# Sample attention: where in a step a unit's value products and its output's eviction stand

### What is the reference?

```python
def nsa_mixer(h, pos0, cmp_past, slc_past, win_past, w_in, cmp_pe, cmp_w1, cmp_b1, cmp_w2, w_out):
    ...
    kc = compress_blocks(full_cmp[:, :, 0], cmp_pe[0], cmp_w1[0], cmp_b1[0], cmp_w2[0])
    vc = compress_blocks(full_cmp[:, :, 1], cmp_pe[1], cmp_w1[1], cmp_b1[1], cmp_w2[1])
    ...
    o_cmp = jnp.einsum('bghtn,bngd->btghd', p_cmp.astype(vc.dtype), vc)
    ...   # top-k over blocks of 64, then attention over the selected blocks
        return jnp.einsum('bqghk,bqgkd->bqghd', pr.astype(g.dtype), g[..., 1, :])
    ...   # sliding window
        return jnp.einsum('bghqk,bkgd->bqghd', pr.astype(kvs.dtype), kvs[:, :, 1])
    ...
    o = (gates[:, :, 0, :, :, None] * o_cmp + gates[:, :, 1, :, :, None] * o_slc + gates[:, :, 2, :, :, None] * o_win)
```

### Which lines change?

In each step of a sequence the value products of unit a move from ahead of the step's first compression phase to behind it, on TensorE; on VectorE the eviction of unit a moves from ahead of the first phase's work (`along`) to behind it. For unit 0 the eviction stood behind it before. Nothing is added or left out.

```diff
@@ def attend (VectorE)
                     if a + 1 < SU:
                         soft_unit(b, o, a + 1)
-                    if a > 0:
-                        out_unit(b, o, a)
                     for n in range(PER[a]):
                         if more:
                             along(b, o + 1, at + n, following)
+                        if n == 0 and a > 0:
+                            out_unit(b, o, a)
                         if n == 0 and a == 0:
                             dve.wait_ge(p_ready, b * SU + (o * SU + CMPU + 1))
@@ def attend (TensorE)
                     if a + 1 < SU:
                         scores(b, o, a + 1)
-                    output(b, o, a)
                     for n in range(PER[a]):
                         if more:
                             phase(b, o + 1, at + n)
+                        if n == 0:
+                            output(b, o, a)
                         if n == 0 and a + 2 in CHUNK:
                             keys(b, o, a + 2)
```

### What did one profiled run look like?

The page is one execution under the profiler, slowest core; times in us unless marked ns, Lnnn a source line. Parts: engine busy times, 40 slices in busy tenths (PEclk is TensorE's granted clock), DMA queues, the critical chain, the costliest instruction groups (busy, mean ns, idle before and its releaser), DMA issues.

```text
span 3111.2 us, 49543 instructions
## 1 busy us (share of the span) xinstructions
PE 2971.5 (96%) x21493; PEld 2561.9 (82%) x21493; DVE 1159.5 (37%) x2679; ACT 910.6 (29%) x1482; POOL 924.7 (30%) x485
## 2 busy tenths in 40 slices
PE   8999999999999999999996899999999988999998
PEld 8989978499898898997995448787877863798996
DVE  1111145411112411114111668777777752411113
ACT  2111221121121211121202554555555552211120
POOL 3333331133333333342422541111211110233331
PEclk9999999999999999999997999999999998999999
DMA  5223322342232322333322003655555562222331
GB/s 150 84 78 82 97 85 85 95 146 94 78 89 72 95 82 75 84 94 76 85 81 63 28 1 132 222 196 212 194 197 208 203 206 94 68 82 75 83 96 53
DMA packets 283016, 335.99 MB, mean 108 GB/s; under 512 B 47181, under 2 KB 233805, under 8 KB 265000
## 3 DMA queue, kind: packets, MB, share of 16 engines
q1 hardware_dynamic: 260128, 188.15, 21.0%
q0 software_dynamic: 21216, 139.89, 12.7%
q10 hardware_dynamic: 1456, 4.78, 0.4%
HBM read 326.57 MB, written 14.58 MB: 110 GB/s over the span
## 4 chain that ended last, share of the span: by engine, by line
PE 85%; DVE 7%; DMA 3%; ACT 2%; issue 2%; POOL 1%; DVEq 0%; ACTq 0%; POOLq 0%
PE psum L1794 35%; PE psum L1916 5%; PE psum L1917 5%; PE psum L1918 5%; PE psum L1975 5%; PE psum L2133 3%; PE psum L2183 3%; PE psum L2185 2%; PE psum L2184 2%; PE psum L2342 2%; DMA big<-in_cache_l_slc_kv,idx 2%; PE psum L1858 2%; PE psum L1854 2%; PE psum L2322 1%; PE psum L2232 1%
## 5 line engine op out<-in xcount | busy, mean ns | idle before, releaser
L697 POOL TENSOR_TENSOR w_lo<-ring,w_hi 128x2048 fp32r<-128x2048 f32 (+2 forms) x160 | 673.9, 4214 | 1274.2 <-ACT w_hi L872 1274.1
L1794 PE MATMUL psum<-x_hi,w_hi 128*128 128x288 f32 x2688 | 577.0, 296 | 8.1 <-DVE h_both L1286 5.7
L1794 PE MATMUL psum<-x_hi,w_lo 128*128 128x288 f32 x2688 | 576.1, 296 | 0.0
L1794 PE MATMUL psum<-x_lo,w_hi 128*128 128x288 f32 x2688 | 576.1, 296 | 0.0
L1794 PEld LDWEIGHTS psum<-x_hi,w_hi 128*128 128x128 f32 x2688 | 433.6, 189 | 10.5 <-issue 8.1
L1794 PEld LDWEIGHTS psum<-x_hi,w_lo 128*128 128x128 f32 x2688 | 433.9, 189 | 0.0
L1794 PEld LDWEIGHTS psum<-x_lo,w_hi 128*128 128x128 f32 x2688 | 433.7, 189 | 0.0
L872 ACT ACTIVATE w_hi<-ring 128x2048 fp32r<-128x2048 f32 (+2 forms) x160 | 281.0, 1762 | 450.1 <-DMA ring<-in_w_ffn_in 213.9
L1281 DVE TENSOR_TENSOR h_both<-act_tmp,psum 128x576 fp32r<-128x576 f32 x88 | 66.3, 754 | 876.9 <-ACT act_tmp L900 876.9
L2183 PE MATMUL psum<-ch_hi,w_hi 128*128 128x256 f32 x1024 | 308.9, 302 | 6.1 <-issue 3.3
L900 ACT ACTIVATE act_tmp<-psum 128x576 f32<-128x576 f32 x88 | 57.3, 651 | 850.7 <-PE psum L1794 818.6
(11 more groups left out here) (285 smaller groups left out, 4075.5 us busy)
## 6 DMA issues: line engine op xcount, KB each, us to landing
ring<-in_w_ffn_in SPq DMA_DIRECT2D x168, 512.0 KB
ring<-in_w_ffn_out SPq DMA_DIRECT2D x32, 1024.0 KB
extras<-in_cache_l_win_kv SPq DMA_DIRECT2D x8, 1024.0 KB, 6.8
out<-in_cache_l_win_kv SPq DMA_DIRECT2D x8, 1008.0 KB, 7.6
ring<-in_w_ffn_out SPq DMA_DIRECT2D x8, 768.0 KB
ring<-in_w_in_even SPq DMA_DIRECT2D x6, 1024.0 KB
ring<-in_w_in_odd SPq DMA_DIRECT2D x6, 1024.0 KB
ring<-in_w_ffn_out SPq DMA_DIRECT2D x8, 512.0 KB
```

The lines of the kernel that those rows point to most:

```text
L697: ins = pool.tensor_tensor(w_lo[0:r, s, c0:c1], ring[0:r, s, c0:c1], w_hi[0:r, s, c0:c1].bitcast(F32), ALU.subtract)
L1794: last = pe.matmul(out[:, c], lhsT, rhs[:, c * TH:(c + 1) * TH], start=start, stop=stop)
```

### What were the times without the change?

| what | value |
|---|---|
| median of 3 runs | 3113.82 us (3112.66 to 3115.28) |
| profiled execution, its own time | 3112.99 us |
| its span | 3111.2 us, mean granted TensorE clock 0.985 |
| TensorE matmul busy | 2971.5 us (96%) |
| VectorE, ScalarE, GpSimd busy | 1159.5, 910.6, 924.7 us |
| chain that ended last | PE 85%, DVE 7%, DMA 3%, ACT 2%, issue 2% |
| stretch 1850 to 2150 us (sample attention) | PE 286.96 of 300 us, DVE 228.70, ACT 166.85 |

### What happened to the run time?

Run time stayed within half a per cent, up by 0.3%.

The changed kernel takes 3122.43 us (median of 13 runs, 3119.67 to 3126.63) against 3113.75 us before (13 runs, 3108.93 to 3119.17): 8.7 us more, a ratio of 1.003 with a 95% interval from 1.0022 to 1.0038. It is slower by 0.3%, outside the range of 3107 to 3122 us by half a microsecond and on the side that had a chance of 0.24.

What follows compares the result with a forecast made beforehand. TensorE was taken to bound the sample attention, with only its waits to win or lose; -9.5 (copies) + 9.5 (last chunk's gather) + 1.5 (chunks 4 to 7) gave about +1 us: 3115 us, range 3107 to 3122.

Steps and rivals of the forecast that it cites:

- the side that had a chance of 0.24: Whole kernel: slower than before, chance 0.24; within 0.2% had 0.58 and faster by over 0.2% had 0.18.
- The frame: Sample attention: TensorE, busy 287 of 300 us, can win or lose only its waits, since no instruction is added or removed.
- The copies: Value products' waits for ScalarE's copy of the probabilities: 9.3 us in about six sequences removed, 9 to 10 us won.
- The gathers: Gathers into key slots freed by the value products: each issued one phase, 1.47 us, later against the transposes needing it.
- the last chunk: Its gather, queued behind two others, is already late; each wait grows about 1.47 us, 9 to 10 us over six or seven sequences.
- the slack of chunks 4 to 7: Gather slack of 1.52 us against 1.47 lost: should just hold, 0 to 0.1 us each, 0 to 3 us in all.
- VectorE: Eviction and phase work on this engine: no wait expected, as the eviction is short and phase work runs two phases ahead.

### Why was the prediction wrong?

It forecast 3115 us, about 1 us more than before, and the kernel took 3122.43 us against 3113.75 us, 8.7 us more.

**The frame failed.** The prediction held that TensorE, busy all the time, could win or lose only its waits, because no instruction was added. But the order of the same matmuls has a price of its own. A passage from matmuls on 64 or 32 columns of the array (scores, value products) to full-width ones costs 0.15 to 0.20 us, and the change split the one part-width group of a step into two. The undisturbed step went from 5.96 to 6.11 us; in runs with 61 of the 64 gathers left out of both orders, TensorE's busy time over six sequences grew by 9.7 us. The sum had no term for it. The Trainium skill, TensorEngine Tiling (Array Packing), section Key Properties, says that changing the tiling mode drains TensorE. The traces agree for each return to full width, with 0.15 to 0.20 us; between scores and products (64 to 32 columns) and on the way into part width they show no time of its own. The trace of the kernel before had already shown the price: a phase's first matmul right after the products takes 0.32 us for 0.12.

**The copies: right, and larger.** The wait for ScalarE's copies of the probabilities was put at 9.3 us in six sequences, and it vanished: 11.5 us over six, 12.2 for the seven that have phases beside them.

**The gathers: right, and smaller.** A gather starts when the value products have read its slot, so one phase later; this was put at 9 to 10 us for the last chunk, 1.47 us for each wait, and 0 to 3 us for the others, 11 in all. TensorE's wait for gathers grew by 7.3 us over six sequences (8.6 to 15.9), 8.3 for seven. The wait for the last chunk's slot `big` grew by 4.0 us and not by 9; the longer steps probably gave part of the time back, as they did where a column was added to each step. That the slack of chunks 4 to 7 would just hold was about right: where there had been no wait for slot `extras`, there were 3.3 us in four waits.

**VectorE: wrong.** No wait was expected from it, because its phase work runs two phases ahead. Waits for the low parts of the compression's inputs and for the next query set rose from 3.0 to 8.8 us over six sequences. The eviction isn't their cause: moved alone it took these waits down and made the kernel 5.8 us faster (3108.14 us, ratio 0.9978, 0.9967 to 0.9989). The likely reason is that VectorE then idles 0.27 us and not 1.52 for the last products of a sequence. In the full change it idles 1.08 us, because the last products come a phase later and the merge, which VectorE must do before the next query set, waits for them. So the change is a good half and a costly half: with the value products moved too, the kernel took about 14 us more than with the eviction alone (3122.43 against 3108.14 us).

**The sum over six sequences**, from the traces: waits for copies -11.5, for key copies -0.9, for gathers +7.3, for VectorE +5.8, busy time +7.4, together +8.1 against 8.24 measured between the ends of sequences. The busy time holds the passages, about 9 us, less a dip of the granted clock that the kernel before had once more.

**The main cause of the measured outcome** is that the value products' move brings two costs of 7 to 10 us each, the passages and the later gathers, against one gain of 11.5 us. Either alone, with VectorE's waits beside it, would have about cancelled the gain. For the gathers this is shown: with 61 of 64 left out in both orders, six sequences take 513.14 us without the change and 513.33 us with it, and the same to 0.1 us in a second pair of runs. For the passages it is a sum of measured terms and not shown by a run that is free of them, since the run that took one of them away (scores moved behind the phase too) had steps 0.20 us shorter but new waits for low parts, 15.5 us, and came to 3125.35 us.

**What stays open.** Whole runs without gathers still stand 5.7 to 6.1 us apart in the median. In the traces 3.7 and 5.7 us of that, at equal work, fall on the last sequence, whose order is the same in both kernels and whose granted clock was 0.91 and 0.94 in one and 0.80 both times in the other. With gathers the last sequence goes the other way, 60.95 us at 0.91 before and 57.57 us at 0.94 after, 1.9 us less after at equal work. In the other kernels tried the clock there was 0.82 to 0.94. Why it is granted so was not tried. So how much of the 8.7 us a change of clock adds or hides is uncertain by some 3 us or more, and the runs without gathers show what the gathers cost in the six sequences, not in the whole time.

### What carries over to other kernels?

Where TensorE is full, count the passages from part-width to full-width matmuls in its order as work (0.15 to 0.20 us each here), and keep part-width groups together. A buffer's last read that moves later moves the refill too: compare the slack of the transfer with the shift, and expect the wait to shrink when the steps grow for another reason. A change of order on two engines is two changes: tried apart, the eviction's move alone was a gain of 0.2%. And bound the stretch in which the order differs before reading a difference of whole runs: here a stretch that the change does not touch moved by 5.7 us with its granted clock.

### What did the runs show of the hardware?

- A one-column full-width matmul (two records in the trace) takes 0.12 us between full-width matmuls and 0.31 us behind the 64-column scores. With 61 of 64 gathers left out, 56 of them behind the scores cost 17.1 us by the medians; in the traces of six sequences it is 0.25 us each.
- The passage costs 0.20 us where a phase follows (0.32 for 0.12) and 0.15 us where the key transposes follow (1.02 for 0.87). Undisturbed steps of 5.96 us (one passage to a phase), 6.11 (one of each) and 5.91 (one to the transposes) fit this to 0.01 us.
- Added work can be nearly free in a loop that waits for transfers: 56 x 0.15 us of passages showed as 2.2 us of time. Over six sequences TensorE's waits fell from 25.2 to 19.6 us, 3.5 of it for one slot's gathers.
- The granted clock of one short stretch moved the time by microseconds: in the last sequence without gathers it was at half for 24 us in one trace and for 7 us in the other, and the stretch took 59.63 against 55.44 us, though it held 12 matmuls fewer.
